# Rounded value matmuls for two groups of a banded attention, with a new order of the last stage

## What was changed

For groups 2 and 3 the probabilities and the values of the band are split into a high and a low half, and the values product becomes six fp32r matmuls. ScalarE copies the high half of `t`, VectorE that of `tb`, and VectorE subtracts for both low halves. One weight piece's high half (piece 21 in order) moves from ScalarE to VectorE. On TensorE, values 2 and turn 3 now stand ahead of the first gate turn and the last gate quad; both residuals and values 3 stand ahead of the first output quad, and the second gate turn behind it. The output sum `f1` moves from bank 3 to bank 2. The orders on ScalarE and VectorE are changed with it.

```diff
--- before.py
+++ after.py
@@ -130,7 +130,7 @@
 USES += [("kv0", 3), ("kv1", 4), ("rtok", 5), ("bq0", 6), ("bq1", 7), ("kr", 0), ("qr0", 1), ("bz0", 2), ("s0", 4), ("sb0", 5),
          ("qr1", 3), ("s1", 0), ("sb1", 1), ("s2", 6), ("sb2", 7), ("bz1", 3), ("t0", 4), ("tb0", 5), ("s3", 0), ("sb3", 1),
          ("a0", 2), ("t1", 4), ("tb1", 5), ("t2", 6), ("tb2", 7), ("a1", 4), ("zs0", 0), ("zt0", 0), ("zt1", 3), ("a2", 5), ("t3", 6),
-         ("tb3", 7), ("f0", 1), ("f1", 3), ("a3", 0)]
+         ("tb3", 7), ("f0", 1), ("f1", 2), ("a3", 0)]
 QUAD_USE = ("kv1", "bq0", "bq1", "bz0", "bz1", "f0", "f1")
 BANK = dict(USES)
 Z_BANK, TURN_BANK, VALUE_BANK = 4, 6, 7
@@ -165,10 +165,10 @@
 VECTOR_STEPS = (
     "late_ready acc_done mk_raw mv_raw mk_sum mq_norm0 mq_norm1 mk_norm gain_ready "
     "win_ready first_row sum0 rot0 sum1 rot1 kd_own sum2 rot2 "
-    "z_gate0 z_gate1").split()
+    "vs2_split z_gate0 z_gate1").split()
 SCALAR_STEPS = (
     "mk_sq mq_sq0 mq_sq1 mq_r mv_r mk_r mv_in "
-    "r_own sq0 v_in r0 sq1 r1 kd_other sq2 r2 q_in0 q_in1 z_act1").split()
+    "r_own sq0 v_in r0 sq1 r1 kd_other sq2 r2 q_in0 q_in1 p_hi2 p_hi3 z_act1").split()
 
 
 
@@ -309,6 +309,9 @@
         kd, q2 = xv[:, 0:4, 512:768], xw[:, :, 512:640]
         vs2 = xv[:, 4:8, 512:768].rearrange("p g (b d) -> p g b d", b=2)
         gt = at("gt", E0 + 9, [KC, P], F32)
+        probs_hi = [at(f"probs_hi{n}", D2 + 12 + 4 * n, [2, HALF], F32R) for n in range(2)]
+        probs_lo = [xh[:, 4 * n:4 * n + 4, 768:1024].rearrange("p (n a) k -> p n a k", n=2) for n in range(2)]
+        vs2_hi, vs2_lo = (t.rearrange("p g (b d) -> p g b d", b=2) for t in (xl[:, 6:8, 768:1024], xh[:, 6:8, 512:768]))
 
         ps = ctx.enter_context(nc.psum_tensor("ps", [P, 8, HALF], F32))
 
@@ -1254,6 +1257,8 @@
                 ready(sc, f"t{g}")
                 if g >= 2:
                     ready(sc, f"a{g - 2}")
+                    sc.activation(probs_hi[g % 2][:, 0, :], bank(f"t{g}"), ACT.Copy).then_inc(*mark(f"p_hi{g}"))
+                    return
                 freed(sc.activation(probs[g % 2][:, 0, :], bank(f"t{g}"), ACT.Copy), f"t{g}")
 
             group_square(0)
@@ -1283,17 +1288,17 @@
             sink_exp(2)
             band_copy(1)
             part_hi(PIECE_ORDER[20])
-            part_hi(PIECE_ORDER[21])
             sink_exp(3)
+            band_copy(2)
             gate_act(0)
-            band_copy(2)
             part_hi(PIECE_ORDER[22])
+            band_copy(3)
+            gate_copy(0)
             gate_act(1)
-            gate_copy(0)
             part_hi(PIECE_ORDER[23])
+            part_hi(PIECE_ORDER[24])
             gate_copy(1)
-            band_copy(3)
-            for i in range(24, 28):
+            for i in range(25, 28):
                 part_hi(PIECE_ORDER[i])
 
         @block.vector
@@ -1308,6 +1313,9 @@
 
             def copy_hi(b):
                 weight_hi(ve, lambda o, i: ve.tensor_copy(o, i), b)
+
+            def part_hi(n):
+                piece_hi(ve, lambda o, i: ve.tensor_copy(o, i), n)
 
             def piece_lo(n):
                 s = PIECE_SLOT[n]
@@ -1941,7 +1949,20 @@
                 ready(ve, f"tb{g}")
                 if g >= 2:
                     ready(ve, f"a{g - 2}")
+                    halves = lambda x: x.rearrange("p (a k) -> p a k", a=2)
+                    high, low = probs_hi[g % 2], probs_lo[g % 2]
+                    link(ve.tensor_copy(high[:, 1, :], bank(f"tb{g}")))
+                    freed(ve.tensor_tensor(low[:, 1], halves(bank(f"tb{g}")), halves(high.bitcast(F32)[:, 1, :]), ALU.subtract),
+                          f"tb{g}")
+                    ve.wait_ge(*marked(f"p_hi{g}"))
+                    freed(ve.tensor_tensor(low[:, 0], halves(bank(f"t{g}")), halves(high.bitcast(F32)[:, 0, :]), ALU.subtract),
+                          f"t{g}")
+                    return
                 freed(ve.tensor_copy(probs[g % 2][:, 1, :], bank(f"tb{g}")), f"tb{g}")
+
+            def values_split():
+                link(ve.tensor_copy(vs2_hi, vs2[:, 2:4]))
+                ve.tensor_tensor(vs2_lo, vs2[:, 2:4], vs2_hi.bitcast(F32), ALU.subtract).then_inc(*mark("vs2_split"))
 
             def band_out(g):
 
@@ -1977,12 +1998,14 @@
             sink_max(3)
             band_copy(1)
             sink_share(2)
+            part_hi(PIECE_ORDER[21])
+            values_split()
+            band_copy(2)
             sink_share(3)
             gate_share(0)
-            band_copy(2)
+            band_copy(3)
+            band_out(0)
             gate_share(1)
-            band_out(0)
-            band_copy(3)
             band_out(1)
             band_out(2)
             band_out(3)
@@ -2599,6 +2622,15 @@
                 emptied(pe, f"tb{g}")
                 open_bank(f"a{g}")
                 for n in range(2):
+                    if g >= 2:
+                        if g + n == 2:
+                            pe.wait_ge(*marked("vs2_split"))
+                        out = bank(f"a{g}").rearrange("d (a k) -> d a k", a=2)
+                        high = probs_hi[g % 2][:, n, :].rearrange("p (a k) -> p a k", a=2)
+                        pe.matmul(out, vs2_hi[:, g - 2, n, :], high, start=(n == 0), stop=False)
+                        pe.matmul(out, vs2_lo[:, g - 2, n, :], high, start=False, stop=False)
+                        ins = pe.matmul(out, vs2_hi[:, g - 2, n, :], probs_lo[g % 2][:, n], start=False, stop=(n == 1))
+                        continue
                     ins = pe.matmul(bank(f"a{g}"), vs2[:, g, n, :], probs[g % 2][:, n, :], start=(n == 0), stop=(n == 1))
                 filled(ins, f"a{g}")
 
@@ -2648,18 +2680,19 @@
             own_quad(QUAD_Z + 1, 2)
             band_turn(2)
             band_values(1)
-            own_quad(QUAD_Z + 1, 3)
-            gate_turn(0)
             band_values(2)
             band_turn(3)
+            gate_turn(0)
+            own_quad(QUAD_Z + 1, 3)
+            pe.wait_ge(sig("x1_kept"), 2 * KC)
+            residual(0)
+            residual(1)
+            band_values(3)
+            out_quad(0, 0)
             gate_turn(1)
-            pe.wait_ge(sig("x1_kept"), 2 * KC)
-            for c in range(PIECES):
-                if c == 1:
-                    band_values(3)
+            out_quad(1, 0)
+            for c in range(1, PIECES):
                 for a in range(2):
-                    if c == 0:
-                        residual(a)
                     out_quad(a, c)
```

## The program it belongs to

```python
def block_attn(args):                      # one block of 128 queries, 256 keys (the band)
    s = einsum("bqkgd,bckd->bkgqc", qb, kb) * scale          # masked to the window
    m = maximum(max(s), sink)
    p = exp(s - m)
    denom = sum(p) + exp(sink - m)
    return einsum("bkgqc,bckd->bqkgd", p / denom, vb)        # the values
...
return (o * silu(z)) @ w_out               # gate, output projection; x + this is the result
```

## Where the time went without the edit

| what | us |
|---|---|
| median of 3 runs | 440.8 |
| lowest, highest | 438.57, 441.74 |
| the profiled execution's own time | 438.17 |
| its span (slowest of 8 cores) | 436.3 |
| the other cores' spans | 435.3 to 435.7 |
| TensorE busy | 429.3 (98%) |
| VectorE, ScalarE, GpSimd busy | 261.0, 267.6, 278.4 |
| granted TensorE clock, mean of each core | 0.999 to 1.0 |

### Profiler output for the unedited kernel

One profiled execution on the slowest core, in us unless ns is written; L12 is line 12 of the kernel. 1 busy time (PEld: TensorE's weight loads), 2 busy tenths in 40 slices (PEclk: granted clock), 3 DMA queues, 4 the chain that ended last, 5 costly groups with the idle time before them and its releaser, 6 DMA issues. The chain is left out here.

```text
span 436.3 us, 7170 instructions; the slowest of 8 cores (435.3 to 436.3 us)
## 1 busy us (share of the span) xinstructions
PE 429.3 (98%) x2692; PEld 374.2 (86%) x2692; DVE 261.0 (60%) x463; ACT 267.6 (61%) x468; POOL 278.4 (64%) x164
## 2 busy tenths in 40 slices
PE   8999999999999999999999999999999999999997
PEld 7888887888788898879998999999999999876665
DVE  2899554446556477667646346775555455768472
ACT  2892667754436667888437756444443578688970
POOL 0004025963325838879962849979888778899775
PEclk9999999999999999999999999999999999999999
DMA  7980463143014023212743656555655588699511
GB/s 158 293 283 6 146 209 129 48 146 98 0 50 144 2 98 102 77 57 94 217 145 98 193 181 198 168 187 185 193 190 171 181 239 238 176 288 288 178 50 48
DMA packets 33626, 64.88 MB, mean 149 GB/s; under 512 B 3100, under 2 KB 22460, under 8 KB 33592
## 3 DMA queue, kind: packets, MB, share of 16 engines
q1 hardware_dynamic: 33048, 64.16, 47.9%
q10 hardware_dynamic: 544, 0.26, 0.2%
HBM read 61.79 MB, written 0.52 MB: 143 GB/s over the span
## 5 line engine op out<-in xcount | busy, mean ns | idle before, releaser
L532 POOL TENSOR_TENSOR weights_a<-weights_in_a,weights_a 128x1024 fp32r<-128x1024 f32 x51 | 121.7, 2401 | 77.1 <-ACT weights_a L725 76.6
L2020 PE MATMUL ps<-xl,weights_a 128*128 128x258 f32 (+3 forms) x304 | 91.3, 300 | 0.0
L2019 PE MATMUL ps<-xh,weights_a 128*128 128x258 f32 (+3 forms) x224 | 70.6, 315 | 0.2 <-DVE h_split L1409 0.2
L2021 PE MATMUL ps<-xh,weights_a 128*128 128x258 f32 (+3 forms) x224 | 68.5, 306 | 0.0
L725 ACT ACTIVATE weights_a<-weights_in_a 128x1024 fp32r<-128x1024 f32 x51 | 53.5, 1056 | 23.8 <-DMA weights_in_a<-in_w 23.6
L2020 PEld LDWEIGHTS ps<-xl,weights_a 128*128 128x128 f32 x304 | 57.4, 189 | 1.7
L1352 DVE TENSOR_TENSOR split_a<-ps,split_a 128x512 fp32r<-128x512 f32 (+1 forms) x32 | 20.9, 654 | 46.2 <-ACT split_a L747 46.2
L2019 PEld LDWEIGHTS ps<-xh,weights_a 128*128 128x128 f32 x224 | 42.2, 188 | 6.2 <-issue 4.5
L2021 PEld LDWEIGHTS ps<-xh,weights_a 128*128 128x128 f32 x224 | 42.2, 188 | 2.1
L532 POOL TENSOR_TENSOR weights_b<-weights_in_b,weights_b 128x1024 fp32r<-128x1024 f32 x16 | 38.3, 2405 | 8.3 <-ACT weights_b L725 8.2
L747 ACT ACTIVATE split_a<-ps 128x512 fp32r<-128x512 f32 (+1 forms) x32 | 18.3, 573 | 31.0 <-PE ps L2066 30.7
(11 more groups left out here) (365 smaller groups left out, 1190.9 us busy)
## 6 DMA issues: line engine op xcount, KB each, us to landing
weights_in_a<-in_w SPq DMA_DIRECT2D x68, 512.0 KB, 4.6
weights_in_b<-in_w SPq DMA_DIRECT2D x22, 512.0 KB, 4.8
weights_in_c<-in_w SPq DMA_DIRECT2D x8, 512.0 KB, 6.9
xin<-in_x SPq DMA_DIRECT2D x5, 512.0 KB, 13.8
vback<-vtok SPq DMA_DIRECT2D x4, 448.0 KB, 3.4
weights_in_a<-in_w SPq DMA_DIRECT2D x3, 384.0 KB, 12.8
xs<-in_x SPq DMA_DIRECT2D x1, 1032.0 KB, 11.1
weights_in_e<-in_w SPq DMA_DIRECT2D x2, 512.0 KB, 14.3
```

Of the source, the lines that this page charges most:

```text
L532: pool.tensor_tensor(wlo[s][:, :, :], wraw[s][:, :, :], whf[s][:, :, :], ALU.subtract).then_inc(sig(f"w_lo{s}"), 1)
L2019: pe.matmul(dst, whi[s][:, k, :], a, start=(n == 0), stop=False)
L2020: pe.matmul(dst, whi[s][:, k, :], z, start=False, stop=False)
L2021: ins = pe.matmul(dst, wlo[s][:, k, :], a, start=False, stop=(n == KC - 1))
```

## Forecast, written ahead of the run

TensorE's chain of waits was taken to bound the last 25 us: -0.9 - 0.7 + 0.5 + 1.8 = +0.7 us, raised to +1.4 by late weights. Predicted 442.0 us, range 438.8 to 444.8.

## Measured

Change in run time: +0.44%.

The changed kernel took 442.26 us, the median of 22 runs, against 440.6 us in 22 runs of the kernel before: a ratio of 1.0044, 95% interval 1.0029 to 1.006, so 1.3 to 2.6 us slower. The time lies within 1% and in the range of the prediction, near its 442.0. All ratios leave out the runs in which some cores had a lower granted clock (458 to 497 us), such as one of 491.13 us here.

A forecast was written before the change was run, and what follows sets the result against it.

The forecast's parts named there:

- Each rounded product costs 1.4 us instead of 1.7: TensorE, values 2 and 3: six rounded matmuls, 1.38 us, replace two full-precision ones, 1.72 us; 0.7 us saved in all.
- TensorE waits 0.5 us for the split of group 2: Values 2 directly follows values 1, while three VectorE passes of 0.69 us follow the turn; TensorE waits about 0.5 us.
- TensorE stalls some 1.8 us for the bank of values 0: Second output sum's bank: VectorE's split and gating take 4.0 us after turn 3, TensorE has less work; stall 1.8 us.
- The last weights come late: ScalarE's second gate copy delays the last low half to about 433.0 us from 431.15; net becomes +1.4 us, not +0.7.
- The sum, +1.4 us: Net over the last 25 us: +0.7 us on TensorE, raised to +1.4 us by the late last weights.
- 442.0 us: Predicted time of the whole kernel, range 438.8 to 444.8 us; chance 0.89 of lying within 1%.
- The rivals named before the runs: For the tail's growth: loss ahead of the band's values; split operations slow by themselves; engines' work bounds the stretch. No chances given.

## Review

### Why the prediction was right, and which of its steps was not

The kernel became slower by 0.44% (442.26 us against 440.6) because, in the last 25 us, TensorE waits three times for 3.3 us in all, where it waited 0.9 us before; the rounded products give back only 0.7 us. From the start of values 1 (the values product of group 1) to the last copy of the output the kernel took 23.85 us instead of 21.65. With the three waits taken down from 3.3 us to 0.6 and the rounded products kept, this stretch took 20.7 to 20.9 us and the kernel 0.26% less than the kernel before (0.09 to 0.43%).

- *Each rounded product costs 1.4 us instead of 1.7.* Right: six matmuls of 0.23 us in the chain against 1.72 us.
- *TensorE waits 0.5 us for the split of group 2.* This step failed: it waited 1.2 us. The forecast said that VectorE's copy of a weight piece and its split of the values fit in its idle time, and priced them as if they ran alone. The last of them, a 512-column subtraction with both inputs in SBUF, began 0.04 to 0.23 us behind a GpSimd subtraction and lasted 2.76 to 2.88 us on all eight cores; alone it takes 0.69. It held the first pass over group 2 back by 0.9 us. With the piece's copy back on ScalarE the subtraction took 0.69 us, the wait fell to 0.6 and the stretch by 0.65 us. The passes themselves were priced right: in that run ScalarE, which had the piece's copy again, held the last of them back by 0.2 us, and on the core where it did so by only 0.05 the wait was 0.46. The rows that would have told stood in the trace before: VectorE's 1024-column subtractions took 2.2 to 3.4 us beside GpSimd and 1.22 us at another place.
- *TensorE stalls some 1.8 us for the bank of values 0, which VectorE frees 4.0 us after turn 3.* Right in its mechanism, 1.5 us in size; VectorE took 3.7 us. With values 3 put ahead of the second residual the wait was gone and the stretch 1.05 us shorter.
- *The last weights come late because ScalarE's second gate copy stands ahead of its last three weight copies, which raises the sum from +0.7 to +1.4 us.* Right: a wait of 0.6 us plus 0.3 us of restart. With the three copies moved ahead of the gate copy the stretch was 0.9 us shorter.
- *The sum, +1.4 us.* The stretch grew by 2.2 us, so the sum was short by over a third. Counted from the start of values 1 (411.48 us in the profile before), the second gate turn ended at 13.3 us where the forecast had 12.7, the last low half was there at 22.1 where it had 21.5, and the last quad took 0.3 us longer than its 1.4. Behind this stand the missed 0.7 us of the split's wait and the restarts, which the forecast left out (the first matmuls behind each wait hold the chain 0.2 to 0.3 us longer, 0.3 us more in all than the restarts of the kernel before), less the 0.3 us by which it took the bank's wait too long.
- *442.0 us.* From the 440.8 us that was known, +1.4 gives 442.2, not 442.0; no reason was given for the difference. That the measured 442.26 lies so near is in part luck: the median moved by 1.7 us with an interval of 1.3 to 2.6, and the 2.2 us of the stretch would fit it as well.

The measured parts add up: 2.5 us more of waiting (3.37 against 0.90) and 0.3 us more of restarts, less 0.7 for the products, make 2.1 of the 2.2 us.

Which part of the change costs? With its order, its bank and its moved weight piece but full-precision products the stretch took 22.2 us: 0.55 of the 2.2 us come from these, 1.65 from the splits, whose three VectorE passes stand between a turn and its product. The rivals named before the runs fell: removing waits did shorten the time, and the subtraction is not slow by itself.

The Trainium skill, page "SBUF — State Buffer", section "SBUF: two separate sides", says that VectorE and GpSimd share a pair of SBUF ports as an exclusive lock: a VectorE operation in a two-port mode, or one with two SBUF inputs while GpSimd's reads SBUF, can't run at once with a GpSimd operation, and the one that starts second is blocked for the whole of the first. The runs agree: the subtraction (two SBUF inputs) waited in one kernel, and when the two were swapped the SBUF-to-SBUF copy waited in its place (2.87 us instead of 0.69), while the passes with an input in PSUM took 0.68 to 0.69 us with GpSimd's next piece running beside them.

Open: in single profiles the values began up to 4 us later on some cores than on others (411.0 to 414.7 us after the change). On two cores a late weight transfer stands at the start of it: TensorE waited 2.0 and 2.1 us for the low half of that piece, and in the 4 us behind that its granted clock was 0.57 and 0.72. A third core was already 2.1 us behind at 362 us. Why the transfers were late is not shown; that the change has no part in it is argued from its place ahead of the change, and from a later kernel, in which one core shows the same.

### What to carry to other kernels

When work moves to an idle engine, read its price from rows where it runs beside the same neighbours, not from its kind alone, and look whether the idle time has a gap of the neighbour as long as the work: here a gap of 1.1 us was asked to take 1.75, and a start 0.04 to 0.23 us behind the neighbour's cost over 2 us. When a wait is removed from a saturated engine's chain, carry the new times through the producers (bank, gating, weight halves) in order. Here the waits taken away one by one gave 1.05, 0.9 and 0.65 us, and all together 3.0; with the bank's wait alone gone, the one for the last weights grew from 0.6 to 0.7. Judge small edits by a stretch that starts at the first changed instruction; here it repeated to 0.1 or 0.2 us on eight cores, where whole times scattered by 1%.

### What the runs showed of the hardware

A blocked VectorE operation shows no idle time in the profile's timeline: the time is in its own busy time (2.76 to 2.88 us for 0.69), so VectorE's total busy time holds it, and the chain shows it as 2.65 us of issue. An SBUF-to-SBUF copy of 1024 columns in 0.69 us costs as little as 512 columns from PSUM, but behind a GpSimd subtraction it took 2.87 us, as the subtraction with two SBUF inputs did. GpSimd loses too: two pieces took 5.13 to 5.20 us with VectorE's subtraction between them and 4.71 without. A wait of TensorE can cost more than its length: behind one of 2.0 us the granted clock was 0.57 for 4 us, and eight small matmuls took 2.08 us instead of 1.13; behind waits of 0.6 to 1.5 us in the last stage it stayed at 1.00.
